# The kept state of a chunked delta-rule scan: joined to PSUM sums by VectorE or by an identity product

**Profile.** One profiled execution on the slowest core, in us unless ns is written; L12 is line 12 of the kernel. 1 busy time (PEld: TensorE's weight loads), 2 busy tenths in 40 slices (PEclk: granted clock), 3 DMA queues, 4 the chain that ended last, 5 costly groups with the idle time before them and its releaser, 6 DMA issues. The chain is left out here.

```text
span 4029.2 us, 93880 instructions
## 1 busy us (share of the span) xinstructions
PE 3651.4 (91%) x39674; PEld 3037.7 (75%) x39674; DVE 2140.5 (53%) x3448; ACT 1845.4 (46%) x2997; POOL 704.3 (17%) x901
## 2 busy tenths in 40 slices
PE   7999999999997888888887889995799999999993
PEld 6777877878786777777786767784688888888883
DVE  5553452553444566666566865555445455444545
ACT  6653543543533555555455453332244444444443
POOL 1111010010112222322221343100011111111110
PEclk8999999999998999999999999997799999999996
DMA  7566565565556444344424476654366666666667
GB/s 266 188 222 207 171 217 174 155 198 143 168 179 139 94 94 91 91 91 91 114 54 127 138 228 218 198 168 189 133 212 219 219 211 206 219 214 214 205 213 299
DMA packets 443710, 702.93 MB, mean 174 GB/s; under 512 B 182488, under 2 KB 321344, under 8 KB 425808
## 3 DMA queue, kind: packets, MB, share of 16 engines
q1 hardware_dynamic: 409504, 587.23, 47.0%
q0 software_dynamic: 33840, 110.40, 8.9%
HBM read 531.97 MB, written 165.56 MB: 173 GB/s over the span
## 5 line engine op out<-in xcount | busy, mean ns | idle before, releaser
L113 PE MATMUL fro__acc<-fro__hT_hi,fro__wh 128*128 128x512 f32 (+1 forms) x1608 | 629.8, 392 | 12.6 <-DVE fro__hT_lo L2674 8.9
L114 PE MATMUL fro__acc<-fro__hT_hi,fro__wl 128*128 128x512 f32 (+1 forms) x1608 | 615.1, 383 | 0.0
L115 PE MATMUL fro__acc<-fro__hT_lo,fro__wh 128*128 128x512 f32 (+1 forms) x1608 | 614.8, 382 | 0.0
L2004 DVE TENSOR_TENSOR fin__wl<-fin__raw,fin__wh 128x4096 fp32r<-128x4096 f32 x96 | 424.6, 4423 | 316.2 <-ACT fin__wh L1948 316.2
L2680 DVE TENSOR_TENSOR fro__wl<-prj__w,fro__wh 128x1024 fp32r<-128x1024 f32 x201 | 246.2, 1225 | 586.6 <-ACT fro__wh L2417 586.2
L1948 ACT ACTIVATE fin__wh<-fin__raw 128x4096 fp32r<-128x4096 f32 x96 | 348.4, 3629 | 190.4 <-PE exp__acc L115 190.3
L113 PE MATMUL exp__acc<-fin__wh,exp__xh 128*128 128x512 f32 x1024 | 399.8, 390 | 0.7 <-DVE exp__xl L2009 0.7
L115 PE MATMUL exp__acc<-fin__wl,exp__xh 128*128 128x512 f32 x1024 | 398.5, 389 | 0.0
L114 PE MATMUL exp__acc<-fin__wh,exp__xl 128*128 128x512 f32 x1024 | 398.4, 389 | 0.0
L113 PEld LDWEIGHTS fro__acc<-fro__hT_hi,fro__wh 128*128 128x128 f32 x1608 | 305.6, 190 | 87.3 <-issue 31.5
L115 PEld LDWEIGHTS fro__acc<-fro__hT_lo,fro__wh 128*128 128x128 f32 x1608 | 305.4, 190 | 59.1
(11 more groups left out here) (466 smaller groups left out, 7385.3 us busy)
## 6 DMA issues: line engine op xcount, KB each, us to landing
fin__raw<-in_w_x SPq DMA_DIRECT2D x96, 2048.0 KB, 7.5
prj__w<-in_w_z SPq DMA_DIRECT2D x201, 512.0 KB, 4.1
s_zT<-fro__pool SPq DMA_DIRECT2D x128, 256.0 KB, 4.5
fro__wm<-in_w_mod POOLq DMA_DIRECT2D x16, 1024.0 KB, 6.2
mix__gate<-s_zT SPq DMA_DIRECT2D x64, 256.0 KB, 4.1
rwc__ways<-s_ways SPq DMA_DIRECT2D x36, 384.0 KB, 4.4
rwc__ways<-s_ways SPq DMA_DIRECT2D x72, 192.0 KB, 4.8
rwc__both<-s_both SPq DMA_DIRECT2D x36, 384.0 KB, 5.7
```

The lines of the kernel that those rows point to most:

```text
L113: pe.matmul(out, sh, mh, start=first, stop=False)
L114: pe.matmul(out, sl, mh, start=False, stop=False)
L115: return pe.matmul(out, sh, ml, start=False, stop=last)
L2004: ve.tensor_tensor(wl[s][:, :, :], raw[s][:, :, :], wh[s][:, :, :], ALU.subtract).then_inc(w_lo, 1)
```

**Timings so far.**

| what | before |
|---|---|
| three runs, median (lowest to highest) | 4034.63 us (4029.87 to 4037.25) |
| profiled execution, its time | 4031.39 us |
| its span | 4029.2 us, 93880 instructions |
| TensorE busy in the span | 3651.4 us (91%) |
| VectorE busy in the span | 2140.5 us (53%) |
| ScalarE busy in the span | 1845.4 us (46%) |
| in 1300 to 2100 us (chunk stage): TensorE, VectorE, ScalarE busy | 680.07, 484.69, 422.23 us of 800 |
| granted TensorE clock in that stretch | 0.98 |

**Reference program.**

```python
def _rwkv7_scan(s0, w, k, v, kk, a, r=None):
    ...
    def step(s, xt):
        wt, kt, vt, kkt, at = xt[:5]
        sa = jnp.einsum('bhvk,bhk->bhv', s, -kkt)
        s = (s * wt[:, :, None, :] + sa[..., None] * (kkt * at)[:, :, None, :]
             + vt[..., None] * kt[:, :, None, :])
        if r is None:
            return s, None
        return s, jnp.einsum('bhvk,bhk->bhv', s, xt[5])
```

**Modification.** The identity product (`kept_state`) is gone, and the first key-value product of a turn now starts the sums. When they are done VectorE adds `Hb` to them and writes a new tile `H`, and then multiplies `H` by the decays into `Hb`. The bank's next users wait for the addition (`hadd`); readers of `Hb` wait for the multiplication (`hup`) as before.

```diff
--- before.py
+++ after.py
@@ -175,6 +175,7 @@
         Gr = [sb(f"Gr{u}", [P, NG, GH, HC]) for u in range(2)]
         R, U, yo = [[sb(f"{n}{t}", [P, 4 * WD]) for t in range(2)] for n in ("R", "U", "yo")]
         TTm = sb("TTm", [P, NG, GH, HC])
+        H = [sb(f"H{d}", [P, 4, WD]) for d in range(2)]
         Hb = [sb(f"Hb{d}", [P, 4, WD]) for d in range(2)]
         fl = sb("fl", [P, 2, 4])
         F = [sb(f"F{u}", [P, 2, 4, WD]) for u in range(B)]
@@ -196,8 +197,8 @@
         const_in, scan_in, zero_ok, copy_ok = [sem(n) for n in ("const_in", "scan_in", "zero_ok", "copy_ok")]
         lds, lsg = [[sem(f"{n}{u}") for u in range(LB)] for n in ("lds", "lsg")]
 
-        N = dict(m1=2, trm=3, bonm=1, t0m=2, xm=2 * LEV, tm=2 * LEV, ttm=LEV, em=2, gm=4, vm0=1, vm1=1, rhm0=1, rhm1=1, uum0=1, uum1=1, ym0=1, ym1=1, sm0=1, sm1=1, km0=1, km1=1,
-                 m1d=4, xb0=2, tt0=2, xd=2 * LEV, ed=2, erc=2, gd=4, hup0=1, hup1=1,
+        N = dict(m1=2, trm=3, bonm=1, t0m=2, xm=2 * LEV, tm=2 * LEV, ttm=LEV, em=2, gm=4, vm0=1, vm1=1, rhm0=1, rhm1=1, uum0=1, uum1=1, ym0=1, ym1=1, sm0=1, sm1=1,
+                 m1d=4, xb0=2, tt0=2, xd=2 * LEV, ed=2, erc=2, gd=4, hadd0=1, hadd1=1, hup0=1, hup1=1,
                  scan=1, dd=1, dd2=1, fld=1, dld=1, betad=1, kappad=1,
                  atb=2, tbc=2 * LEV, ttc=LEV - 1, t32=2, tt32=1, eal=1, erho=1, ebk=1, fex=1, trc=3, bonc=1,
                  rhc0=1, rhc1=1, uc0=1, uc1=1, yc0=1, yc1=1, al=1, rho=1, imt=2, tth=1, tti=1)
@@ -566,8 +567,10 @@
                 d = j % 2
                 u, k = (j, 1) if t == 0 else (j + 2, 0)
                 ve.wait_ge(S[f"sm{t}"], at(f"sm{t}", j))
+                tt(H[d][:, :, :], EB[:, 0:256].rearrange("p (q c) -> p q c", q=4), Hb[d][:, :, :], ALU.add).then_inc(S[f"hadd{t}"], 1)
                 ve.wait_ge(S["fex"], at("fex", u))
-                tt(Hb[d][:, :, :], EB[:, 0:256].rearrange("p (q c) -> p q c", q=4), F[u % B][:, k, :, :], ALU.mult).then_inc(S[f"hup{t}"], 1)
+                ve.wait_ge(S[f"hadd{t}"], at(f"hadd{t}", j))
+                tt(Hb[d][:, :, :], H[d][:, :, :], F[u % B][:, k, :, :], ALU.mult).then_inc(S[f"hup{t}"], 1)
             ve.wait_ge(scan_in, 16 + START)
             for part in (running, centred, exclusive, scaled_removal, scaled_keys):
                 part(0)
@@ -703,7 +706,7 @@
             def errors(j, g):
                 pe.wait_ge(S["t32"], at("t32", j, g + 1))
                 if g == 0 and j:
-                    pe.wait_ge(S["hup0"], at("hup0", j - 1))
+                    pe.wait_ge(S["hadd0"], at("hadd0", j - 1))
                 if g == 1 and j:
                     pe.wait_ge(S["yc0"], at("yc0", j - 1))
                 for h in range(GH):
@@ -762,25 +765,18 @@
                         m = mm(PB[t][r, part(0, q)], Gr[j % 2][r, n // GH, n % GH, :], R[t][r, part(0, q)], start=False, stop=True, skip_group_check=True)
                 m.then_inc(S[f"uum{t}"], 1)
 
-            def kept_state(j, t):
-                pe.wait_ge(S["gd"], at("gd", j + t))
-                if t == 0 and exists(j - 1) and exists(j + 1):
-                    pe.wait_ge(S["hup1"], at("hup1", j - 1))
-                for r in map(side, range(2)):
-                    m = mm(EB[r, 0:256], ident[r, r], Hb[j % 2][r, :, :].rearrange("p q c -> p (q c)"), start=True, stop=False, skip_group_check=True)
-                m.then_inc(S[f"km{t}"], 1)
-
             def state(j, t):
                 u, s = j % B, turn_of(j, t)
                 pe.wait_ge(S[f"uc{t}"], at(f"uc{t}", j))
-                if s:
-                    pe.wait_ge(S[f"km{t}"], at(f"km{t}", j))
+                pe.wait_ge(S["gd"], at("gd", j + t))
+                if t == 0 and exists(j - 1) and exists(j + 1):
+                    pe.wait_ge(S["hadd1"], at("hadd1", j - 1))
                 for key, val in ((kappa_t[u], v_t[u]), (beta_t[u], U[t])):
                     for q in range(4):
                         for e in range(2):
                             r = side(e ^ s)
                             m = mm(EB[side(e), part(0, q)], key[r, head(q, e)], val[r, part(0, q) if val is U[t] else head(q, e)],
-                                   start=False, stop=val is U[t], skip_group_check=True)
+                                   start=(val is not U[t] and q == 0), stop=val is U[t], skip_group_check=True)
                 m.then_inc(S[f"sm{t}"], 1)
 
             def outputs(j, t):
@@ -813,8 +809,6 @@
                     double(0, h)
                 if exists(h - 2):
                     solve(h - 2, 1)
-                    if exists(h):
-                        kept_state(h - 2, 1)
                 if inverting:
                     couple(1, h)
                 if exists(p):
@@ -835,7 +829,6 @@
                     couple(3, h)
                 if exists(p):
                     solve(p, 0)
-                    kept_state(p, 0)
                 if inverting:
                     double(3, h)
                     couple(4, h)
```

**Effect.** Change in run time: +0.31%.

The changed kernel takes 4046.85 us (median of 21 runs, 4035.91 to 4058.42), the kernel before 4034.63 us (21 runs): ratio 1.0031, 95% interval 1.0022 to 1.0040. It is 12 us slower.

What follows compares the result with a forecast made beforehand. No engine is full in the chunk stage; the chain of each slab's inverse between TensorE, VectorE and ScalarE was taken to bound it. Saved products -19, turn zero's pass +13, turn one's overruns +4: about -2 us, 4033 us, range 4018 to 4049.

Steps and rivals of the forecast that it cites:

- The extra pass costs 0.41 us, 0.45 with the handover: Chunk stage, each call: one added VectorE pass over 128x256 takes 0.41 us, 0.45 with the handover to the dependent multiply.
- At turn zero nothing hides it, for it stands between the two mask passes: Turn zero: VectorE runs there without a pause, so the delay passes on whole, except in about a quarter of slabs.
- TensorE's wait for the rounded error: Turn zero: VectorE's dense run ends in the rounded error, for which TensorE waits 32 times, so the pass's delay arrives there.
- The multiply stays as short as the old one: Both turns: the likeliest sum counts the added pass and handover, 0.45 us, and nothing for a longer multiply.
- its strongest way to slower: Multiply reads SBUF twice beside GpSimd: 0.3 us per slab at turn zero, 10 us; turn one's saving half lost; 4051 us.
- the likeliest case: Whole kernel: -19 + 13 + 4, about -2 us, so 4033 us; faster by over 0.2% 0.30, within 0.41, slower 0.29.
- The product saved at turn one returns 0.44 us a slab, 15 us: Turn one: the identity product stands in the chain before the next level's product; each slab gets back about 0.44 us.
- The product saved at turn zero returns 0.1 us a slab, the pass costs 13 us there: Turn zero: the next product waits for ScalarE's copy anyway, so 0.1 us back; the pass costs 0.45 x 28, 13 us.
- Turn one's pass overruns its slack, 4 us: Turn one: the added pass falls into idle time before the next level mask, overrunning now and then, say 4 us.
- the sum -19 + 13 + 4: Whole kernel: -19 us for saved identity products, +13 for turn zero's pass, +4 for turn one's overruns; about -2 us.

**Why the prediction was wrong.**

The forecast was 4033 us, 2 us less than before. Measured were 4046.85 us, 12 us more: inside the range of 4018 to 4049 us, but the other way.

The main cause of the 12 us: the new multiply reads both operands from SBUF, and where GpSimd was running a 128x512 operation of its own it stood still until 0.28 us after that one's end. That made it 0.71 us on average where the old one took 0.41. With the sum kept in PSUM instead, and the same passes in the same places, the kernel took 0.9993 of the time before (4033.24 us) instead of 1.0031. With the addition at turn zero alone, keeping the sum in PSUM brought 1.0032 down to 1.0008.

The Trainium skill, page "SBUF — State Buffer", section "Who interferes with whom", states the rule: a VectorE instruction with two inputs in SBUF contends with a GpSimd instruction that reads SBUF, and one with at most one input there, outside the two-port modes, does not. The traces agree: 44 of 44 multiplies that met a GpSimd operation waited for its end, and with one operand in PSUM all 70 took 0.42 to 0.43 us, 47 of them under the same GpSimd operations.

Point by point:

- **The extra pass costs 0.41 us, 0.45 with the handover.** Right: 0.415 us each, and the multiply starts 0.52 us after the addition does, 0.07 us more than was put.
- **At turn zero nothing hides it, for it stands between the two mask passes.** Right in place: with turn zero alone changed the kernel took 4050.66 us against 4036.02, with turn one alone 4035.42. The path on from there was another: the forecast had the delay end in TensorE's wait for the rounded error, and that wait stayed as it was (10.7 us before, 11.2 after). What is new is a wait of 10.1 us for ScalarE's copy `v_t` at the start of the slab's inverse, and it was there in the two kernels whose multiply at turn zero stood still, and in no other. With the sum in PSUM, where the bank is released by the multiply, TensorE waited for the multiply itself instead, 8.5 us, at the slab's product for the error.
- **The multiply stays as short as the old one.** This step of the sum failed. The prediction had seen another operation of this kind, the key scaling, at 1.20 us beside GpSimd, and had named the case as its strongest way to slower: 0.3 us in each slab at turn zero, 10 us, with half of turn one's saving lost, 4051 us. Measured: 0.73 us on average at turn zero, 0.30 us more than the 0.42 of an unhindered one, times 36 is 11 us. The mechanism was there; its price came out right as a mean of 26 multiplies held by 0.42 us on average and 10 not held at all. It was left out of the likeliest case, though GpSimd's subtraction follows ScalarE's copy of the inverse in every slab and was at work in 26 of 36 turns.
- **The product saved at turn one returns 0.44 us a slab, 15 us.** The local size was right and its reach was wrong. The next level's product does come 0.43 us sooner. But with turn one alone changed the kernel took 0.9999 of the time before, and with that product issued twice 0.9992. TensorE's pauses take up the difference: issued twice, the product adds 15 us of work and the issue waits fall from 100.3 to 83.2 us. The step that failed is that it "stands in the chain, and each slab should get back about 0.44 us"; TensorE's 100.3 us of issue waits in this stage were the sign of another limit.
- **The product saved at turn zero returns 0.1 us a slab, the pass costs 13 us there.** With turn zero alone changed and the multiply unhindered: 1.0008, 3 us (less than 7 by the interval). The forecast net of 13 - 3.5, about 9 us, was too high.
- **Turn one's pass overruns its slack, 4 us.** Turn one alone changed was no slower, but that is the pass net of its saved product, and no run parts the two. Its multiply was held too, 0.66 us on average; but the scaling pass `beta` behind it, which reads two operands from SBUF as well and had met the same GpSimd operation before (977 ns on average), fell to 704 ns. There the wait only changed hands. With the sums in PSUM, turn zero alone changed took 1.0008 and both turns 0.9993, 6 us less but not clear of zero, so once nothing stands still turn one may return a part of its saving.

So the sum -19 + 13 + 4 should have been: about 0 for turn one's product and pass together, about 3 us for turn zero's pass net of its product, and about 10 us for the standstill. That is 13 us, and 12 were measured. So close an agreement is in part luck, as each of the three terms is known to some 4 to 6 us only.

Not settled: whether the pauses or the clock take back more of turn one's saving. With turn one alone changed the mean granted clock was 0.959 over 12 runs, before 0.963 over 29, with turn zero alone changed 0.962 over 12. In the profiled executions a slab without half clock (1.2 instead of 2.4 GHz) took 23.79 us with turn one alone changed and 24.04 before; over all 35 slabs it was 24.42 and 24.17 us. In the traces of the seven kernels the clock fell 81 times between 1300 and 2130 us, 77 of them in or right after an idle stretch of TensorE of 1.3 to 4.2 us, the other four after one of 0.8 to 1.0 us. So the two come together, and no run here parts them. Nor is it settled why these pauses were longer with the standstill (81.1 us with both turns changed, 67.7 with the sum in PSUM, 59.5 before); a part of the 12 us may reach the end that way.

**What to carry to other kernels.**

Before moving work to VectorE, look at which memory each operand comes from and at what GpSimd does at that moment: here the multiply with two SBUF operands lasted until GpSimd's running operation had ended, and the one with an operand in PSUM took 0.42 us all the same. Where the pass had slack (turn one), the wait moved from the next such operation to this one; in the dense run (turn zero) it was paid about in full. Keeping the sum in PSUM is the remedy, and its price is that the bank's next users wait for the second pass, not the first.

And when TensorE shows issue waits in a stage, time taken from it just ahead of them need not be time gained. A cheap test is to issue the product twice: here the kernel didn't get slower (0.9992), and removing the product at turn one had not made it faster (0.9999).

**What the runs showed of the hardware that was not expected.**

TensorE's long pauses in the chunk stage look like waits for its instructions. In the kernel before, 36 pauses over 1.2 us lie between 1300 and 2100 us, such as this one, with nothing to wait for but issue (timeline of TensorE):

```profile
1917.63 0.65 PE L782 MATMUL rwc__EB<-rwc__v_t,rwc__kappa_t 64*64 64x64 f32 x15
1920.54 0.27 PE L782 MATMUL rwc__EB<-rwc__v_t,rwc__kappa_t 64*64 64x64 f32 x1 [2.25 <-issue]
```

They lie at multiples of 126.3 products from each other (126, 379, 631, 758, 1262, ...), each product with its weight load, and each of the 36 ends 1.2 to 1.6 us after a packet of 16384 bytes of the instruction queue had been moved; here the packet ran from 1918.13 to 1919.16 and TensorE went on at 1920.54. In the kernel with the doubled product there are 22 such pauses, again all at such distances. The narrow view of the DMA engines around that packet, 1917 to 1921 us (busy tenths in 40 slices):

```profile
DMA  8989999999999999999999999999755320025465
```

The instruction packet goes while the loads of the next slab keep the engines over 90% busy. The others are mostly like it: from 2 us ahead of an instruction packet to its end, the packets of the loads and stores took 99% of the 16 engines' time on average for the 36 instruction packets with a pause behind them, and 23% for the other 142. That the loads delay the instructions is likely, but no run took them away.

The Trainium skill, page "Runtime: NRT & Kernel Launch", section "Instruction fetch mechanics", says that instructions are refilled in blocks of 16 KiB, 256 instructions each. The trace agrees: 16384 bytes, and 126.3 pairs of product and weight load are 253 instructions, with room for 3 that the profile doesn't count. The page calls the cost of crossing a block mostly hidden. In this stage that holds for 142 of 178 blocks; the other 36 cost 59.5 us in 800 us, and the measurement decides.
